# Expert weights of a two-layer encoder loaded as one run of 48 KB per partition, a down matrix with the next expert's gate and up matrices

## The diff under test

On the host, one array `w_expert` of shape (2, 33, 128, 3, 4096) holds for index e and each partition the down matrix of expert e-1, then gate and up of expert e: 48 KB in one run. From expert 7 on (`CHAIN_E`) one load of 6 MB brings the down matrix of e and gate and up of e+1 into three neighbouring places, in the loop in turn into the two halves of the ring. `late` grows to three places, and `gate` becomes its third. Experts 4 to 6 take other places, and the loop over chained loads starts at 12 instead of 10. The last expert's gate and up, and the last two down matrices, are loaded by themselves as before.

```diff
-LOOP_E = 10
+LOOP_E = 12
+CHAIN_E = 7
@@ place(l, e, k), after e == DEPTH_E
+    if k == 2:
+        if e < CHAIN_E:
+            return (3 * a + 2, 3 * b + 2, 8)[e - DEPTH_E - 1]
+        return 3 * chain_set(e, a)
+    if e <= CHAIN_E:
+        return (3 * a, 3 * b, 6, AHEAD)[e - DEPTH_E - 1] + k
+    return 3 * chain_set(e - 1, a) + 1 + k
+
+def chain_set(e, a):
+    if e < CHAIN_E + 3:
+        return (a, 1 - a, 2)[e - CHAIN_E]
+    return a if e % 2 == 0 else 1 - a
+
+def pieces(e, k):
+    if k == 2:
+        return 5 if e == DEPTH_E else 1
+    if e <= DEPTH_E:
+        return 1
     if e == DEPTH_E + 1:
-        return (3 * a, 3 * a + 1, 3 * b + 2)[k]
-    if e == DEPTH_E + 4:
-        return (AHEAD, WIDE, 3 * b + 2)[k]
-    if e == DEPTH_E + 5:
-        return (3 * a, 3 * a + 1, 3 * a + 2)[k]
-    return ((6, 7, 3 * a + 2), (3 * b, 3 * b + 1, 8))[e % 2][k]
+        return 2
+    return 1 if k == 0 and (e <= CHAIN_E or e == NE - 1) else 0
@@ tiles
-        gate = sb("gate", [P, 16, S])
-        late = sb("late", [P, 2 * SLOT_W])
+        late = sb("late", [P, 3 * SLOT_W])
+        gate = late[:, 2 * SLOT_W:].rearrange("p (c s) -> p c s", c=16)
@@ loads
+        def run_of(s, n):
+            if s < RING:
+                return ring[:, s:s + n, :].rearrange("p s n -> p (s n)")
+            return late[:, (s - RING) * SLOT_W:(s - RING + n) * SLOT_W] if s < AHEAD else deep[:, 0:n * SLOT_W]
+
         def pair_load(l, e, s):
-            return both, t["w_expert_pair"][l, e, :, :, :].rearrange("p k n -> p (k n)")
+            return run_of(s, 2), t["w_expert"][l, e, :, 1:3, :].rearrange("p k n -> p (k n)")
+
+        def chain_load(l, e, s):
+            return run_of(s, 3), t["w_expert"][l, e + 1, :, :, :].rearrange("p k n -> p (k n)")
...
+                def chain_in(e, s, event, used):
+                    wait(sp, event, l, used)
+                    d, src = chain_load(l, e, s)
+                    sp.dma_start(d, src).then_inc(landed[s], 16)
+
-                for e, k, used in ((6, 2, 1), (5, 0, 2), (4, 2, 2), (6, 0, 3), (5, 2, 3), (7, 0, 4), (8, 0, 5), (7, 2, 5),
-                                   (9, 0, 6), (8, 2, 7), (9, 2, 6)):
-                    if k == 0:
-                        pair_in(e, place(l, e, 0), used)
-                    else:
-                        part_in(e, k, place(l, e, k), ("down_mm", used))
+                for e in range(DEPTH_E + 1, CHAIN_E):
+                    part_in(e, 2, place(l, e, 2), ("down_mm", e - DEPTH_E))
+                    pair_in(e + 1, place(l, e + 1, 0), e - DEPTH_E + 1)
+                for e, event, used in ((7, "down_mm", 5), (8, "down_mm", 6), (9, "down_mm", 7), (10, "gu_mm", 9), (11, "gu_mm", 10)):
+                    chain_in(e, place(l, e, 2), event, used)
...
                 with sp.Fori(0, (NE - 2 - LOOP_E) // 2) as i:
                     for b in range(2):
-                        pair_in(i * 2 + (LOOP_E + b), place(l, LOOP_E + b, 0), i * 2 + (LOOP_E + b - 1))
-                        part_in(i * 2 + (LOOP_E + b), 2, place(l, LOOP_E + b, 2), ("down_mm", i * 2 + (LOOP_E + b - 1)))
+                        chain_in(i * 2 + (LOOP_E + b), place(l, LOOP_E + b, 2), "gu_mm", i * 2 + (LOOP_E + b))
...
-                for e in (NE - 2, NE - 1):
-                    pair_in(e, place(l, e, 0), e - 1)
+                pair_in(NE - 1, place(l, NE - 1, 0), NE - 2)
                 part_in(NE - 2, 2, place(l, NE - 2, 2), ("down_mm", NE - 3))
@@ host
+    w = np.zeros((DEPTH, NE + 1, P, 3, SLOT_W), np.float32)
+    for k, n in enumerate(("down", "gate", "up")):
+        first = 1 if n == "down" else 0
+        w[:, first:first + NE, :, k, :] = np.reshape(inputs[f"w_expert_{n}"], (DEPTH, NE, P, SLOT_W))
+    arrays["in_w_expert"] = w
```

More of the change, by code:

```diff
@@ L92, in place @@
         return (AHEAD, WIDE, SPLIT)[k]
-    if e == DEPTH_E + 1:
-        return (3 * a, 3 * a + 1, 3 * b + 2)[k]
-    if e == DEPTH_E + 4:
-        return (AHEAD, WIDE, 3 * b + 2)[k]
-    if e == DEPTH_E + 5:
-        return (3 * a, 3 * a + 1, 3 * a + 2)[k]
-    return ((6, 7, 3 * a + 2), (3 * b, 3 * b + 1, 8))[e % 2][k]
+    if k == 2:
[9 more added lines that the diff above has]
+    return a if e % 2 == 0 else 1 - a
 def mixer_loads(l, s):
@@ L107, in pieces @@
 def pieces(e, k):
-    if e > DEPTH_E + 1 and k == 1:
-        return 0
-    return 2 if e == DEPTH_E + 1 and k < 2 else 5 if (e, k) == (DEPTH_E, 2) else 1
+    if k == 2:
+        return 5 if e == DEPTH_E else 1
+    if e <= DEPTH_E:
+        return 1
+    if e == DEPTH_E + 1:
+        return 2
+    return 1 if k == 0 and (e <= CHAIN_E or e == NE - 1) else 0
 def expert_loads_on(l, s, e_end):
@@ L176, in layers_program @@
         hT = wide[:, NT * D:SLOT_W].rearrange("p (c s) -> p c s", c=KC)
-        gate = sb("gate", [P, 16, S])
         qT = sb("qT", [P, NT, 4, P])
-        late = sb("late", [P, 2 * SLOT_W])
-        late0, late1 = late[:, 0:SLOT_W], late[:, SLOT_W:]
+        late = sb("late", [P, 3 * SLOT_W])
+        late0, late1 = late[:, 0:SLOT_W], late[:, SLOT_W:2 * SLOT_W]
+        gate = late[:, 2 * SLOT_W:].rearrange("p (c s) -> p c s", c=16)
         yaT = sb("yaT", [P, 4, S])
@@ L380, in expert_load @@
             if k < 2:
-                return slot3(s, KC, FE), t["w_expert_pair"][l, e, :, k, :].rearrange("p (c f) -> p c f", c=KC)
+                return slot3(s, KC, FE), t["w_expert"][l, e, :, 1 + k, :].rearrange("p (c f) -> p c f", c=KC)
             return slot(s).rearrange("p (h n) -> p h n", h=2), \
-                t["w_expert_down"][l, e, :, :].rearrange("(p h j) d -> p h (j d)", h=2, p=P)
+                t["w_expert"][l, e + 1, :, 0, :].rearrange("p (h n) -> p h n", h=2)
+        def run_of(s, n):
+            if s < RING:
+                return ring[:, s:s + n, :].rearrange("p s n -> p (s n)")
+            return late[:, (s - RING) * SLOT_W:(s - RING + n) * SLOT_W] if s < AHEAD else deep[:, 0:n * SLOT_W]
         def pair_load(l, e, s):
-            both = late[:, :] if s == RING else deep[:, :] if s == AHEAD else \
-                ring[:, s:s + 2, :].rearrange("p s n -> p (s n)")
-            return both, t["w_expert_pair"][l, e, :, :, :].rearrange("p k n -> p (k n)")
+            return run_of(s, 2), t["w_expert"][l, e, :, 1:3, :].rearrange("p k n -> p (k n)")
+        def chain_load(l, e, s):
+            return run_of(s, 3), t["w_expert"][l, e + 1, :, :, :].rearrange("p k n -> p (k n)")
         def spread(ap):
@@ L465, in _ @@
                         if l > 0:
-                            wait(sp, "gu_mm", l - 1, DEPTH_E + 5)
+                            wait(sp, "gu_mm", l - 1, CHAIN_E + 1)
                         sp.dma_start(*expert_load(l, DEPTH_E, 0, AHEAD)).then_inc(landed[AHEAD], 16)
@@ L484, in split_in @@
                     wait(sp, used[0], l, used[1])
-                    src = t["w_expert_down"][l, DEPTH_E, :, :].rearrange("(p r) d -> p r d", p=P)[:, row, a:b]
+                    src = t["w_expert"][l, DEPTH_E + 1, :, 0, :].rearrange("p (r d) -> p r d", r=4)[:, row, a:b]
                     sp.dma_start(dst, src).then_inc(landed[SPLIT], 16)
@@ L526, in pair_in @@
                     sp.dma_start(d, src).then_inc(landed[s], 16)
-                for e, k, used in ((6, 2, 1), (5, 0, 2), (4, 2, 2), (6, 0, 3), (5, 2, 3), (7, 0, 4), (8, 0, 5), (7, 2, 5),
-                                   (9, 0, 6), (8, 2, 7), (9, 2, 6)):
-                    if k == 0:
-                        pair_in(e, place(l, e, 0), used)
-                    else:
-                        part_in(e, k, place(l, e, k), ("down_mm", used))
+                def chain_in(e, s, event, used):
[7 more added lines that the diff above has]
+                    chain_in(e, place(l, e, 2), event, used)
                 if l == DEPTH - 1:
-                    wait(sp, "gu_mm", l, DEPTH_E + 5)
+                    wait(sp, "gu_mm", l, CHAIN_E + 1)
                     sp.dma_start(fin_row, t["final_norm_g"].rearrange("(o n) -> o n", o=1)).then_inc(s_fin, 16)
@@ L550, in _ @@
                             for k in range(3):
-                                sp.dma_start(*expert_load(l, e, k, place(l, DEPTH_E + 1, k))).then_inc(OV[l]["landed"], 16)
+                                sp.dma_start(*expert_load(l, e, k, 6 + k)).then_inc(OV[l]["landed"], 16)
                             sp.wait_ge(OV[l]["down"], j + 1)
@@ L925, in overflow @@
             def overflow(l):
-                ov, s = OV[l], [place(l, DEPTH_E + 1, k) for k in range(3)]
+                ov, s = OV[l], [6, 7, 8]
                 over = pe.value_load(ctl[0:1, 0:1], min_val=0, max_val=MAX_OVER)
@@ L2111 @@
         "w_out", "ffn_norm_g", "w_router_group", "b_router_group", "w_router_expert", "b_router_expert",
-        "w_expert_down", "final_norm_g"]
+        "final_norm_g"]
 def kernel(**inputs):
@@ L2120 @@
     arrays = {f"in_{n}": np.ascontiguousarray(inputs[n]) for n in _INS}
```

(3 more changed lines are left out.)

## The computation

```python
for l in range(DEPTH):                                  # 2
    h = _rmsnorm(x, attn_norm_g[l])
    x = x + _mixer(h, w_in[l], sink_logits[l], lower_bounds[l], hgrn_norm_g[l],
                   w_up_attn[l], w_up_hgrn[l], w_out[l])
    h = _rmsnorm(x, ffn_norm_g[l])
    x = x + _hier_moe(h, ...)                           # 32 experts, top 2
return _rmsnorm(x, final_norm_g)

def block_fn(args):                                     # one expert e, its tokens idx
    e, idx = args
    hb = x_pad[idx]
    return (jax.nn.silu(hb @ w_gate[e]) * (hb @ w_up[e])) @ w_down[e]
```

## Baseline

| | |
|---|---|
| median of three runs | 1369.3 us (1366.67 to 1369.5) |
| profiled execution | 1371.02 us, span 1369.2 us |
| TensorE matmul busy | 1176.0 us, 86% |
| VectorE, ScalarE busy | 512.2 us (37%), 350.9 us (26%) |
| DMA | 63134 packets, 468.23 MB, mean 342 GB/s |
| chain that ended last | PE 53%, DMA 36%, DVE 6% |

### One profiled run, no edit

How to read it: one execution, slowest core, us unless ns; L and a number is a source line. 1 busy time by engine, 2 the same in 40 slices (tenths; PEclk the granted TensorE clock), 3 DMA queues, 4 the chain that set the end, 5 groups by cost and what they waited for, 6 DMA issues and landing times.

```text
span 1369.2 us, 27017 instructions
## 1 busy us (share of the span) xinstructions
PE 1176.0 (86%) x11438; PEld 737.4 (54%) x11438; DVE 512.2 (37%) x1161; ACT 350.9 (26%) x1000; POOL 4.0 (0%) x10
## 2 busy tenths in 40 slices
PE   9999999899967777777899999998998767767785
PEld 8888886544433333333487888864444333333342
DVE  3554442535423322322345534334353322322323
ACT  2437640122211111111124467201121111111112
POOL 0000000000000000000000000000000000000000
PEclk9999999999999989989999999999999998998997
DMA  9923365899999999999994233659999999999995
GB/s 336 329 100 124 123 271 213 324 427 430 429 428 433 427 432 431 427 433 428 411 383 139 93 129 126 282 215 410 428 426 429 432 428 433 429 430 433 428 429 219
DMA packets 63134, 468.23 MB, mean 342 GB/s; under 512 B 14489, under 2 KB 18769, under 8 KB 44882
## 3 DMA queue, kind: packets, MB, share of 16 engines
q1 hardware_dynamic: 62466, 466.06, 82.8%
q10 hardware_dynamic: 592, 1.06, 0.2%
HBM read 466.06 MB, written 1.05 MB: 341 GB/s over the span
## 4 chain that ended last, share of the span: by engine, by line
PE 53%; DMA 36%; DVE 6%; ACT 2%; issue 2%; SPq 0%; ACTq 0%; DVEq 0%
DMA ring<-in_w_expert_pair 20%; DMA late<-in_w_expert_pair 16%; PE score L860 14%; PE unit L644 13%; PE unit L641 7%; PE turn L885 3%; DVE yaT L1897 3%; PE unit L796 2%; PE score L724 1%; PE score L780 1%; PE unit L767 1%; PE turn L767 1%; PE out L780 1%; PE out L796 1%; PE turn L876 1%
## 5 line engine op out<-in xcount | busy, mean ns | idle before, releaser
L644 PE MATMUL unit<-deep,ring 128*128 128x256 f32 x896 | 199.0, 380 | 0.0
L1896 DVE TENSOR_SCALAR yaT<-yaT 64x256 f32<-64x256 f32 x64 | 18.3, 285 | 482.6 <-ACT qT L1365 482.6
L860 PE MATMUL score<-ring,qT 128*32 128x256 f32 x2176 | 148.1, 427 | 48.3 <-DMA ring<-in_w_expert_pair 47.1
L644 PEld LDWEIGHTS unit<-deep,ring 128*128 128x128 f32 x896 | 168.2, 190 | 24.8 <-issue 3.0
L860 PE MATMUL score<-late,qT 128*32 128x256 f32 x1664 | 118.2, 442 | 64.6 <-DMA late<-in_w_expert_pair 63.3
L860 PEld LDWEIGHTS score<-ring,qT 128*32 128x32 f32 x2176 | 75.7, 119 | 117.9 <-DMA ring<-in_w_expert_pair 56.7
L844 PE MATMUL score<-x,ft 128*32 128x256 f32 x1024 | 130.1, 636 | 5.5 <-issue 5.5
L860 PEld LDWEIGHTS score<-late,qT 128*32 128x32 f32 x1664 | 59.1, 122 | 121.9 <-issue 85.3
L1364 ACT ACTIVATE yaT<-score 64x256 f32<-64x256 f32 x64 | 24.1, 377 | 380.3 <-PE score L860 380.3
L1897 DVE RECIPROCAL yaT<-yaT 64x256 f32<-64x256 f32 x64 | 111.7, 1745 | 2.2
L641 PE MATMUL unit<-ring,deep 128*128 128x256 f32 x448 | 98.8, 380 | 0.0
(11 more groups left out here) (279 smaller groups left out, 1324.6 us busy)
## 6 DMA issues: line engine op xcount, KB each, us to landing
ring<-in_w_expert_pair SPq DMA_DIRECT2D x28, 4096.0 KB, 23.7
late<-in_w_expert_pair SPq DMA_DIRECT2D x24, 4096.0 KB, 23.4
ring<-in_w_expert_down SPq DMA_DIRECT2D x34, 2048.0 KB, 20.9
gate<-in_w_expert_down SPq DMA_DIRECT2D x26, 2048.0 KB, 21.8
ring<-in_w_in SPq DMA_DIRECT2D x19, 2048.0 KB, 15.8
ring<-in_w_expert_pair SPq DMA_DIRECT2D x8, 2048.0 KB, 7.3
deep<-in_w_expert_pair SPq DMA_DIRECT2D x4, 2048.0 KB, 15.4
ring<-in_w_out SPq DMA_DIRECT2D x4, 2048.0 KB, 8.3
```

Of the source, the lines that this page charges most:

```text
L644: m = pe.matmul(b[:, 256 * a:256 * a + 256], w[:, c, c0 + P * a:c0 + P * a + P], h[:, c, :], start=(c == 0), stop=(c == KC - 1))
L860: m = pe.matmul(part(HB, b)[32 * q:32 * q + 32, :], hs[:, b, c % 2, c // 2, :], (wg, wu)[q // 2][:, c, :].rearrange("p (m j) -> p m j", j= ...
```

## Timing with the edit

The edit hardly moved the run time (+0.35%).

The kernel after takes 1372.89 us (median of 8 runs, 1370.51 to 1377.07), the kernel before 1367.99 us (8 runs, 1364.21 to 1371.13): 1.0035 of the time before, 95% interval 1.0021 to 1.0049, so slower by some 5 us. Run once more, beside 24 runs of the kernel before, the ratio was 1.0023 (1.0006 to 1.0039).

The account below looks back on a forecast made before the run. Weight loading was taken to bound the kernel from a layer's seventh expert on. Fewer packets save 3.5 us or none, with no queue gap and nothing added on the path: likeliest 1366.0 us, range 1360 to 1372.

Parts of the forecast that it names:

- the load of weights bounds the kernel where the change acts: From a layer's seventh expert on, 16 always busy DMA engines at 430 GB/s set the time; 14.6 us per expert.
- TensorE multiplies for 4 to 6 us and then waits some 25 us: Steady stretch: TensorE was said to wait most of each 29.2 us period of two experts for the next pair.
- one packet of 48 KB is cheaper than one of 16 and one of 32: Chained loads: eight packets fewer per engine and expert save 0.08 us, 3.5 us in all, or none if engines overlap it.
- The price: Fixed cost per packet on one engine, some 9 ns, from 85 ns for 2 KB against 914 ns for 24 KB.
- the queue would not run dry: Chained loads: each is issued about 6 us after the load two before landed, so no gap was estimated.
- The slack: When a chained load is issued, the load between was said to have 8 to 9 us left.
- The strongest way to a slower time: Two places for the loop: engines ahead run out, 0.15 us per load, 46 loads, about 1376 us; slower in all 0.14.
- nothing is added on the path: Layer's end: first input load, waiting for expert 30's down product near 675 us, lands near 683, before use at 686.6.

## Afterwards

### Why the prediction was wrong

The forecast was 1366.0 us, 3.3 us faster than the 1369.3 us then known, and the kernel became slower, 1372.89 against 1367.99 us. "Slower" had been given a chance of 0.14.

- **That the load of weights bounds the kernel where the change acts** held for the loop, where all 16 DMA engines are busy at 430 to 431 GB/s before and after, and failed at the end of the second layer.
- **That TensorE multiplies for 4 to 6 us and then waits some 25 us** misread the chain of waits: its 25.14 us are the time of a transfer, from issue to landing, and TensorE does the rest of its work meanwhile. From 1100 to 1200 us TensorE is busy for 73.7 us, and what it waits for landings is 19.2 us in six waits, the longest 4.1 us (the two rows below this list). So the room for work put off behind a landing was some 3 us per expert, not 25.
- **That one packet of 48 KB is cheaper than one of 16 and one of 32** was right, and the size roughly: 9 ns per packet and 3.5 us in all were forecast. The packets take 0.614, 1.216 and 1.816 us (medians), so 14 ns are saved each time. Landings for two experts come every 29.07 us instead of 29.2, which over 46 chained loads makes about 3 us. With each load cut in two again, all else kept, the kernel took 1376.8 us, 4.1 us more. (The price had been worked out from a stretch said to hold nearly all packets of 2 KB, of which 3210 of 6949 are under 2 KB; the 85 ns that came of it for a packet of 2 KB fit the median of 86 ns in the packet records.) The Trainium skill, DMA: Bandwidth & Descriptors, section Specifications, puts the fabric's ceiling at 435 GB/s. The trace agrees that little was left: 430 GB/s before.
- **That the queue would not run dry** was right in the loop, within what matters: each engine stood idle for 0.4 us in the first layer's loop and 0.2 us in the second's. The slack was overrated, as the 16 engines do not end together: their completions of one load lie 3 to 5 us apart, so the foremost engines run out at times. But issuing the down matrix some 4 us earlier removed such gaps and no time (1376.47 against 1376.8 us), and a further delay of 1.5 us per load moved the time by 1.9 us, which the intervals don't tell from nothing. The next layer's first input load, forecast to land near 683 us, landed at 683.1 us.
- **The strongest way to a slower time, dry engines in the loop at 1376 us,** came near the measured time by luck: it put 6.9 us on gaps that measured 0.6 us in all.
- **That nothing is added on the path** is the step that failed. It was checked for transfers and not for what waits for them. One load has one landing: expert e's down product cannot start until expert e+1's gate and up matrices are there as well, and then it stands ahead of e+1's gate and up product, with the sums behind it. Before, it was done while the pair was on its way. In the loop the 14.5 us to the next landing absorb this. At a layer's end nothing follows that could: expert 30's gate and up product began 4.0 us after its matrices had landed in the first layer (656.18 to 660.18 us) and 5.6 us after in the second (1331.54 to 1337.18 us, partly at the lower clock), where before it began at the landing. The last expert's follows 9 us behind it, 2.2 us after its own pair's landing in the first layer and 5.0 us after in the second (1341.26 to 1346.21 us). In another execution TensorE stopped in mid-course and ran at a lower clock there, and the last one began 7.1 us after its pair's landing.

TensorE's waits for landings before, 1100 to 1200 us: what waited for what, us in total, times, longest us.

```profile
PE score L860 <- DMA late<-in_w_expert_pair: 12.2, 3, 4.1
PE score L860 <- DMA ring<-in_w_expert_pair: 7.0, 3, 3.7
```

**The main cause is this coupled landing, and it costs at the layer's end.** With only the last two chained loads of each layer taken apart, each matrix load with its own landing, and all others left at 48 KB, the kernel took 1367.0 us instead of 1372.7 us, and was 0.9984 (0.9967 to 1.0000) of the time before. With all loads apart in the new places and order it took 1367.6 us, against 1376.5 us for the same transfers behind one wait. These pairs ran on different chips; by the ratios to the kernel before, 0.9984 against 1.0023 and 0.9995 against 1.0061, the gains are 5.3 and 9.0 us. Each is uncertain by 3 or 4 us, an estimate from the intervals of the ratios, so the two gains may be one and the same.

In which layer the loss falls is less sure. The traces show it in the second alone: from the first mixer product of that layer to the end the merged kernel took 683.7 and 688.0 us in two executions, with the last two loads apart it took 679.2 us and with all apart 681.1 us. The first layer's end came no later than before (685.1 and 684.6 against 686.4 us). There, and in the first of the two executions in the second layer too, the granted clock gave back what the late start took: the last gate and up product and the last down product took 5.49 and 3.54 us before, right behind a wait, and 3.88 and 1.91 us after.

The Trainium skill, DMA: Bandwidth & Descriptors, section Why a DMA increments its semaphore by 16 and not by 1, says that the engines finish independently and that only the full count means that the data is there. The traces agree: the 16 completions of one load lie 3 to 5 us apart, and TensorE starts 0.14 us after the last, though the down matrix is a third of the load.

Open is how much of the 4 us of the long packets is kept once the end is mended: with long packets and the end apart it was 1367.0 us, with short ones and all apart 1367.6 us, and those intervals overlap.

### What to carry to other kernels

Merging loads merges their landings: ask which product needed only the first part, and what that product then holds up. In the stretch bound by the transfers it cost nothing that could be measured here; in the last few steps, where the compute chain sets the end, leaving the loads apart gained 5.3 us. So merge inside and leave the ends apart. The length of a transfer in the chain of waits is not the idle time of the engine that it releases: read that from the engine's own waits. When single traces of two kernels show the same span, look at where in the spread of its own runs each one lies before reading anything from their difference.

### What the runs showed that was not expected

- Above 16 KB per run there is almost nothing left to win: 614 ns for 16 KB, 1216 for 32 KB and 1816 for 48 KB on one engine, so one packet of 48 KB saves about 14 ns, 0.8% of the 1830 ns of the two that it replaces.
- One wait in place of two lowered TensorE's granted clock in the loop from 0.93 to 0.86, with the same work and the same DMA rate. Why is not shown: the waits for a landing in 100 us were no longer than before (15.1 us in six, the longest 4.2, against 19.2 and 4.1). Its matmuls took 78.4 instead of 73.7 us out of 100, and that by itself cost nothing there.
- In the code behind the loop TensorE stopped for 1.95 us in the middle of a product with nothing that it waited for in the profile, and what followed ran at a granted clock of 0.70. The next gate and up product began 3.2 us later than in the other execution, and the last one 2.1 us later. The two kernels with the last loads apart have such a stop in the same product too, of 0.9 and 1.4 us, and are fast.
